# Routing's tail in other PSUM banks, with bias products and unread products placed in TensorE's pauses and the combination weights transposed behind the first gather

**Profile.** One profiled execution on the slowest core, in us unless ns is written; L12 is line 12 of the kernel. 1 busy time (PEld: TensorE's weight loads), 2 busy tenths in 40 slices (PEclk: granted clock), 3 DMA queues, 4 the chain that ended last, 5 costly groups with the idle time before them and its releaser, 6 DMA issues.

```text
span 1356.0 us, 14231 instructions
## 1 busy us (share of the span) xinstructions
PE 1271.3 (94%) x5600; PEld 534.0 (39%) x5600; DVE 352.4 (26%) x618; ACT 216.1 (16%) x357; POOL 27.9 (2%) x74
## 2 busy tenths in 40 slices
PE   4999999999879999999999999999999999999995
PEld 1445588778433333333333332233223222232321
DVE  2557787231331211121112111121111111111112
ACT  3156731120110100010001000011000000010001
POOL 2000000000000000000000000000000000000000
PEclk9899999999979999999999999999999999999999
DMA  9632569788269589999999999999999999999994
GB/s 351 225 106 93 174 219 384 258 337 301 87 252 394 234 326 421 421 421 421 422 421 421 421 421 421 421 420 421 422 421 421 421 421 421 421 421 421 421 421 200
DMA packets 98290, 476.05 MB, mean 351 GB/s; under 512 B 8912, under 2 KB 42896, under 8 KB 46000
## 3 DMA queue, kind: packets, MB, share of 16 engines
q1 hardware_dynamic: 93840, 455.82, 83.1%
q0 software_dynamic: 2848, 18.88, 3.6%
q10 hardware_dynamic: 1536, 0.46, 0.2%
HBM read 474.07 MB, written 1.05 MB: 350 GB/s over the span
## 4 chain that ended last, share of the span: by engine, by line
PE 53%; SPq 20%; DMA 16%; ACT 4%; DVE 4%; issue 2%; DVEq 0%; ACTq 0%
SPq L374 19%; PE bank L693 17%; DMA arena<-in_exp_w 12%; PE bank L705 11%; PE bank L608 9%; DMA arena<-in_w_in 3%; PE bank L675 3%; PE bank L716 3%; PE bank L597 2%; PE bank L539 2%; PE bank L740 1%; PE bank L752 1%; PE bank L570 1%; PE bank L683 1%; ACT arena L858 1%
## 5 line engine op out<-in xcount | busy, mean ns | idle before, releaser
L693 PE MATMUL bank<-arena,temps 128*64 128x512 f32 x2112 | 476.1, 597 | 32.1 <-DMA arena<-in_exp_w 31.7
L693 PEld LDWEIGHTS bank<-arena,temps 128*64 128x64 f32 x2112 | 142.4, 136 | 363.5 <-issue 263.1
L705 PE MATMUL bank<-arena,temps 128*64 128x512 f32 x1056 | 233.9, 595 | 0.7 <-DVE temps L1337 0.6
L1330 DVE TENSOR_SCALAR temps<-bank 128x512 f32<-128x512 f32 x33 | 22.8, 691 | 717.3 <-PE bank L693 717.3
L705 PEld LDWEIGHTS bank<-arena,temps 128*64 128x64 f32 x1056 | 72.9, 137 | 138.3 <-issue 132.0
L608 PE MATMUL bank<-arena 128*128 128x256 f32 x512 | 111.6, 379 | 3.4 <-DMA arena<-in_w_in 3.3
L946 ACT ACTIVATE temps<-temps 128x512 f32<-128x512 f32 x33 | 20.8, 629 | 543.2 <-DVE temps L1330 543.2
L608 PEld LDWEIGHTS bank<-arena 128*128 128x128 f32 x512 | 97.1, 190 | 19.0 <-issue 6.1
L675 PE MATMUL bank<-vtokb,hot 128*64 128x512 f32 x264 | 67.3, 632 | 0.0
L716 PE MATMUL bank<-temps,hot 64*128 64x512 f32 x264 | 65.6, 615 | 0.8 <-ACT temps L952 0.8
L597 PE MATMUL bank<-arena 128*128 128x512 f32 x128 | 58.4, 615 | 2.7 <-DMA arena<-in_w_in 2.7
(11 more groups left out here) (242 smaller groups left out, 784.8 us busy)
## 6 DMA issues: line engine op xcount, KB each, us to landing
arena<-in_exp_w SPq DMA_DIRECT2D x384, 1024.0 KB, 26.3
arena<-in_w_in SPq DMA_DIRECT2D x20, 1024.0 KB, 6.3
arena<-in_w_mod POOLq DMA_DIRECT2D x16, 1024.0 KB, 8.0
arena<-in_w_mod SPq DMA_DIRECT2D x8, 1024.0 KB, 15.9
arena<-in_w_pool_proj SPq DMA_DIRECT2D x4, 1024.0 KB, 5.5
arena<-in_w_rnn_proj SPq DMA_DIRECT2D x4, 1024.0 KB, 6.6
arena<-in_w_out SPq DMA_DIRECT2D x4, 1024.0 KB, 10.5
arena<-in_lru_wa SPq DMA_DIRECT2D x8, 256.0 KB, 3.3
```

What stands on the lines that cost most here:

```text
L693: last = mm(psum[4 + q][h * SLOTS:(h + 1) * SLOTS, :], xg[:, k // 4, k % 4, :], wslot[s][:, q, h * HALF:(h + 1) * HALF], start=False, stop ...
L705: last = mm(psum[6][h * SLOTS:(h + 1) * SLOTS, :], actT[:, k // 4, k % 4, :], wslot[s][:, kk, h * HALF:(h + 1) * HALF], start=(k == 0), st ...
L1330: v.tensor_scalar(glu, psum[4][:, :], LIMIT, None, ALU.min).then_inc(glu_ready, 1)
```

**Starting point.**

| what | value |
|---|---|
| time, median of 3 | 1357.57 us (1357.53 to 1358.22) |
| the profiled execution's own time | 1357.71 us |
| its span in the profile | 1356.0 us |
| mean granted TensorE clock | 0.986 |
| TensorE matmul busy | 1271.3 us (94%) |
| VectorE busy | 352.4 us (26%) |
| ScalarE busy | 216.1 us (16%) |
| bytes moved by DMA, mean rate | 476.05 MB, 351 GB/s |
| chain of waits by engine | PE 53%, SP queue 20%, DMA 16%, ACT 4%, DVE 4% |

**Task.**

```python
def moe(h, w_r, b_r, w1, b1, w2, b2):
    logits = (h @ w_r + b_r).astype(jnp.float32)
    top_v, top_i = lax.top_k(logits, TOP_K)
    top_w = jax.nn.softmax(top_v, axis=-1)
    comb = jnp.einsum('nk,nke->ne', top_w, jax.nn.one_hot(top_i, N_EXPERTS, dtype=jnp.float32)).astype(h.dtype)
    out = jnp.zeros_like(h)
    for e in range(N_EXPERTS):
        z = h @ w1[e] + b1[e]
        glu = jnp.minimum(z[:, :D_FF], SWIGLU_LIMIT)
        lin = jnp.clip(z[:, D_FF:], -SWIGLU_LIMIT, SWIGLU_LIMIT)
        act = glu * jax.nn.sigmoid(SWIGLU_ALPHA * glu) * (lin + 1)
        out = out + comb[:, e:e + 1] * (act @ w2[e] + b2[e])
    return out
```

**Modification.** The second half of the jobs' tail moves to other banks (`vt` 2 and 3 to banks 0 and 1, `lg` 1 to 7, both `rk` to 6), so that banks 4 and 5 are free from the first half on. There the bias products of item 0 now run, ahead of `vt` 2; the first item leaves them out later. Eight products of `ones` by `slotno`, 128x512, are added, whose results nothing reads: six before `vt` 2 waits for its tokens, one at the start of `lg` 1, one at the start of `rk` 1. The transposes of the combination weights are no longer a job ahead of the first gather; they come behind the first gather and its token transposes, in bank 0, with semaphores of their own. The first token transposes go through bank 1.

```diff
--- before.py
+++ after.py
@@ -29,6 +29,7 @@
 TOPK = 4
 SLOTS = 64
 MORE = 16
+FILL = (6, 1, 1)
 CPI = 12
 TWICE = 2
 NP = E + 1
@@ -84,7 +85,6 @@
     plan += [("rp", c, "V") for c in range(4)]
     for t in range(TT):
         plan += [("vt", 2 * t, "A"), ("vt", 2 * t + 1, "V"), ("lg", t, "V"), ("rk", t, "V")]
-    plan += [("ct", 0, "V")]
     return plan
 
 
@@ -232,6 +232,7 @@
             sem(n) for n in ("mod_used", "mod_turned", "gm_done", "uT_act", "uT_dve"))
         modrow_ready, coef_read, wo_landed, wo_done = (
             sem(n) for n in ("modrow_ready", "coef_read", "wo_landed", "wo_done"))
+        ct_done, ct_read = sem("ct_done"), sem("ct_read")
         brow_landed, rows_ready = sem("brow_landed"), sem("rows_ready")
         bsel_ready, xgt_ready, xT_done, xg_ready = sem("bsel_ready"), sem("xgt_ready"), sem("xT_done"), sem("xg_ready")
         actT_done, actT_ready = sem("actT_done"), sem("actT_ready")
@@ -272,8 +273,15 @@
             read_at.append((reader, reads[reader]))
         JOBS = len(read_at)
 
+        TAIL_BANK = {("rk", 0): 6, ("vt", 2): 0, ("vt", 3): 1, ("lg", 1): 7, ("rk", 1): 6}
+        BANK_AFTER = {("rk", 0): ("vt", 1), ("lg", 1): ("lg", 0), ("rk", 1): ("rk", 0)}
+
         def bank_of(kind, n):
-            return psum[4 + number[kind, n] % 4]
+            return psum[TAIL_BANK.get((kind, n), 4 + number[kind, n] % 4)]
+
+        def read_of(kind, n):
+            reader, count = read_at[number[kind, n]]
+            return (read_act if reader == "A" else read_dve), count
 
         def cols(w, c):
 
@@ -516,9 +524,15 @@
             mm = nc.tensor.matmul
             job = [0]
 
-            def start_job():
+            def start_job(kind, n):
 
                 m = job[0]
+                if (kind, n) in TAIL_BANK:
+                    if (kind, n) in BANK_AFTER:
+                        pe.wait_ge(*read_of(*BANK_AFTER[kind, n]))
+                    else:
+                        pe.wait_ge(v_ready, 1)
+                    return bank_of(kind, n)
                 if m >= 4:
                     reader, count = read_at[m - 4]
                     pe.wait_ge(read_act if reader == "A" else read_dve, count)
@@ -540,6 +554,30 @@
                               wo_w[k // 2][:, k % 2, h * HALF:(h + 1) * HALF], start=(k == 0), stop=(k == KT - 1))
                 if k1 == KT:
                     last.then_inc(wo_done, 1)
+
+            def fill(b, n):
+
+                for _ in range(n):
+                    mm(b[:, :], ones[:, :], slotno[:, :], start=True, stop=True)
+
+            def first_bias():
+
+                pe.wait_ge(late_landed, 16 * 6)
+                pe.wait_ge(bsel_ready, 1)
+                pe.wait_ge(*read_of("vt", 0))
+                bank_read(4)
+                bias_products()
+
+            def bias_products():
+
+                for q in range(4):
+                    h = q % 2
+                    r = slice(q * E, (q + 1) * E)
+                    mm(psum[4 + q // 2][h * SLOTS:(h + 1) * SLOTS, :], bselq[r, q, :], b1r[r, :], start=True, stop=False)
+
+            def bank_read(b):
+
+                pe.wait_ge(*read_of(*max((key for key in number if bank_of(*key) is psum[b]), key=lambda key: number[key])))
 
             def mod_columns(k0, k1):
 
@@ -580,7 +618,7 @@
                     for j in range(4):
                         last = nc.tensor.transpose(psum[1][:, j * P:(j + 1) * P], modrow[:, j * P:(j + 1) * P], ident[:, :])
                     last.then_inc(mod_turned, 1)
-                b = start_job()
+                b = start_job(kind, n)
                 if kind == "vec":
                     nc.tensor.transpose(b[:, 0:P], vstage[:, 0:P], ident[:, :])
                     end_job(nc.tensor.transpose(b[:, P:P + 64], vstage[0:64, P:2 * P], ident[0:64, 0:64]))
@@ -631,6 +669,9 @@
                         wo(0, 1)
                         wo(1, 0)
                         wo(1, 1, 0, 2)
+                    if n == 2:
+                        first_bias()
+                        fill(psum[0], FILL[0])
                     pe.wait_ge(v_ready, t + 1)
                     for j in range(4):
                         k = 4 * q + j
@@ -640,6 +681,8 @@
                     if n == 0:
                         wo(1, 1, 2, 6)
                         pe.wait_ge(late_landed, 16 * 6)
+                    if n == 1:
+                        fill(b, FILL[1])
                     pe.wait_ge(read_act, read_at[number["vt", 2 * n]][1])
                     pe.wait_ge(read_dve, read_at[number["vt", 2 * n + 1]][1])
                     for k in range(KT):
@@ -651,21 +694,20 @@
                     pe.wait_ge(mask_ready, 1)
                     end_job(mm(b[:, 0:E], upper[:, :], mask[:, 0, :], start=True, stop=True))
                 elif kind == "rk":
+                    fill(b, FILL[2])
                     mm(b[:, 0:E], ones[:, :], mask[:, 0, :], start=True, stop=False)
                     pe.wait_ge(mask_ready, 2)
                     mm(b[:, 0:E], upper[:, :], mask[:, 1, :], start=False, stop=True)
                     mm(b[:, E:2 * E], ones[:, :], mask[:, 0, :], start=True, stop=False)
                     end_job(mm(b[:, E:2 * E], ones[:, :], mask[:, 1, :], start=False, stop=True))
-                elif kind == "ct":
-                    pe.wait_ge(comb_ready, 1)
-                    for t in range(TT):
-                        last = nc.tensor.transpose(b[0:E, t * P:(t + 1) * P], comb_v[:, t, :], ident[:, :])
-                    end_job(last)
-
-            def bank_read(b):
-
-                reader, count = read_at[max(n for n in range(JOBS) if 4 + n % 4 == b)]
-                pe.wait_ge(read_act if reader == "A" else read_dve, count)
+
+            def turn_weights():
+
+                pe.wait_ge(comb_ready, 1)
+                pe.wait_ge(*read_of("vt", 2))
+                for t in range(TT):
+                    last = nc.tensor.transpose(psum[0][0:E, t * P:(t + 1) * P], comb_v[:, t, :], ident[:, :])
+                last.then_inc(ct_done, 1)
 
             def gather(n):
 
@@ -679,8 +721,9 @@
             def turn_tokens(n):
 
                 pe.wait_ge(xgt_ready, n + 1)
+                b = psum[1] if isinstance(n, int) and n == 0 else psum[4]
                 for j in range(4):
-                    last = nc.tensor.transpose(psum[4][:, j * P:(j + 1) * P], xgt[:, j * P:(j + 1) * P], ident[:, :])
+                    last = nc.tensor.transpose(b[:, j * P:(j + 1) * P], xgt[:, j * P:(j + 1) * P], ident[:, :])
                 last.then_inc(xT_done, 1)
 
             def first_map(i):
@@ -719,7 +762,7 @@
 
             def bias_rows():
 
-                pe.wait_ge(read_dve, read_at[number["ct", 0]][1])
+                pe.wait_ge(ct_read, 1)
                 pe.wait_ge(b2_landed, 16)
                 for t in range(TT):
                     for half in range(2):
@@ -729,15 +772,9 @@
             def item(i, first=False, last=False):
                 pe.wait_ge(bsel_ready, i + 1)
                 pe.wait_ge(xg_ready, i + 1)
-                if first:
-                    pe.wait_ge(late_landed, 16 * 6)
-                    bank_read(5)
-                else:
+                if not first:
                     pe.wait_ge(gt_ready, i)
-                for q in range(4):
-                    h = q % 2
-                    r = slice(q * E, (q + 1) * E)
-                    mm(psum[4 + q // 2][h * SLOTS:(h + 1) * SLOTS, :], bselq[r, q, :], b1r[r, :], start=True, stop=False)
+                    bias_products()
                 first_map(i)
                 if first:
                     bias_rows()
@@ -762,9 +799,9 @@
 
             bank_read(6)
             gather(0)
-            bank_read(4)
+            pe.wait_ge(*read_of("vt", 3))
             turn_tokens(0)
-
+            turn_weights()
             pe.wait_ge(table_ready, 1)
             bank_read(7)
             for q in range(2):
@@ -939,7 +976,8 @@
                 act.wait_ge(gather_done, n + 1)
                 a.activation(xgt, psum[6][:, :], ACT.Copy).then_inc(xgt_ready, 1)
                 act.wait_ge(xT_done, n + 1)
-                a.activation(xg, psum[4][:, :].rearrange("p (j h c) -> p h j c", j=4, h=2), ACT.Copy).then_inc(xg_ready, 1)
+                b = psum[1] if isinstance(n, int) and n == 0 else psum[4]
+                a.activation(xg, b[:, :].rearrange("p (j h c) -> p h j c", j=4, h=2), ACT.Copy).then_inc(xg_ready, 1)
 
             def item(i, last=False):
                 act.wait_ge(glu_ready, i + 1)
@@ -1296,8 +1334,8 @@
                                              vals[0:MORE, :], ALU.is_equal, ALU.mult)
             link(ins)
             v.tensor_reduce(tabf, look, AX.X, ALU.add).then_inc(table_ready, 1)
-            b = job_of("ct", 0)
-            v.tensor_copy(combT, b[0:E, 0:SEQ]).then_inc(read_dve, 1)
+            dve.wait_ge(ct_done, 1)
+            v.tensor_copy(combT, psum[0][0:E, 0:SEQ]).then_inc(ct_read, 1)
```

(1 more changed line is left out.)

**Predicted.** Bounds: the table of items with the bias products behind it, then the expert weight stream. Terms: 3.3 us up to the table plus 1.6 behind it, 4.9, less a little for the clock: 1353.0 us, range 1349.8 to 1356.2.

**Outcome.** The edit hardly moved the run time (-0.49%).

The changed kernel takes 1352.35 us in the median of five runs (1350.18 to 1353.30), against 1358.22 us for the kernel before beside it (five runs, 1357.53 to 1360.17). The ratio is 0.9951 with a 95% interval of 0.9936 to 0.9965, so the change makes the kernel 0.35 to 0.64% faster. The profiled execution took 1350.40 us and spans 1348.7 us, 7.3 us under the span of before.

The account below looks back on a forecast made before the run.

Parts of the forecast that it names:

- The clock in the pause: TensorE's 6.27 us wait before the second half's transposes: clock is 0.50 there; bias and unread products should hold it up.
- The way to a slower kernel: In the pause: fill fails to hold the clock, runs past the tokens' arrival, delays transposes; 1359 us, chance of slower 0.06.
- The saving of 3.3 us up to the table: Second half's tail: transposes save about 0.9 us, logits 1.7, rank products about 0.7; the table comes 3.3 us earlier.
- The bias products and six unread ones fill more than half of the pause and end before the tokens come: In TensorE's 6.27 us pause: these products take over half of it and finish before the second half's tokens arrive.
- The gather at full rate: Item 0's gather: full clock, with the weights' transposes off its path, brings gathered tokens forward by over 3.3 us.
- The 1.6 us saved behind the table: Between table and item 0's first map: no more waiting for bias products and gathered tokens, together about 1.6 us.
- A clock that may fall ahead of the first map: Thin stretch before item 0's first map: the clock may fall there, so a little of the gain was taken back.
- The 0.3 us taken back: Allowance off the 4.9 us sum, for a clock that may fall in the thin stretch before item 0's first map.
- The way to the end: From item 0 through the weight stream, which stands still until item 3 frees a slot: earlier start arrives in full.

**Why the prediction was right, and where its steps were off.**

The prediction was 1353.0 us (1349.8 to 1356.2); 1352.35 us was measured. **The main cause:** the start of expert item 0 came 5.2 us earlier, item 3's 5.1 us, and the weight stream carried this to the end (5.3 us in the profiles). Two things made it earlier. Unread products in TensorE's pause kept its clock up, and so the ranks and the table of items came 3.2 us earlier. The new order took the bias products and the wait for the gathered tokens from behind that table, a further 2.0 us.

**The clock in the pause: right.** Before, TensorE waited 6.27 us for the second half's tokens; the granted clock fell from 1.00 to 0.50, the lower of its levels of 1.2 and 2.4 GHz. The second half's logits took 3.59 us against 1.87 us for the first half's. With the pause filled the clock read 1.00 there and the logits took 1.94 us. The Trainium skill ("TensorE: Matmul & The Clock Gate", section "HAM oscillation — how this bites in real kernels") describes matmuls that run at half rate behind a wait in which the engine idles; this trace agrees. With the unread products taken out and the rest of the change kept, the logits were back at 3.59 us and the time at 0.9979 of before (0.9964 to 0.9993), against 0.9951 for the whole change. So the bias products alone (1.09 us of work) do not hold the clock, and the new order is not the whole gain. The way to a slower kernel, that the unread products would not hold the clock, did not come about.

**The saving of 3.3 us up to the table: right.** It was 3.22 us: 0.93 up to the copied transposes, 1.66 in the logits, 0.63 in the rank products.

**"The bias products and six unread ones fill more than half of the pause and end before the tokens come": too low.** The prediction took the six products for shorter than they are. With the bias products they took 6.4 us, all of the pause, and by the profile ended 0.25 us after VectorE's last step on the tokens. They cost nothing: the transposes of the tokens started 0.08 us behind that step, against 0.16 us before. A seventh, by an estimate from the 0.90 us that one took here, would have delayed them by most of its length.

**"The gather at full rate": wrong, and without effect.** The clock fell at 379 us, behind waits of 0.66 and 0.83 us around the rank products, and the gather took 3.35 us (3.68 before). The table still came last: the gathered tokens were done at 384.3 us and the table at 385.8 us. That is so because the transposes of the combination weights moved. With them back ahead of the gather, and all else kept, the tokens came last, item 0 started 1.3 us later, and the time was 0.9973 of before (0.9960 to 0.9986); this interval overlaps that of the whole change (0.9936 to 0.9965).

**The 1.6 us saved behind the table: mis-sized.** It was 2.0 us: from the table to the first map it took 2.27 us before and 0.30 us after. The term left out the time up to the products that move the table, 0.4 us before; TensorE was then still at the transposes of the gathered tokens. With the unread products taken out, the new order gave the same: 0.31 us from the table to the first map. How the 2.0 us divide between the early bias products and the later transposes of the combination weights was not measured one by one.

**The two parts together.** The ranks and the table came 3.2 us earlier by the unread products, and the way from the table to item 0 became 2.0 us shorter by the new order: 5.2 us. The new order alone moved item 0 by 2.02 us (time 0.9979 of before, 0.9964 to 0.9993). The unread products alone moved it by only 1.87 us (time 0.9978 of before, 0.9966 to 0.9991), though table and gathered tokens both came 3.2 us earlier up to the transposes of these tokens. What was lost is the clock behind the table: it read 0.50 there, where the kernel before had come back to 1.00, so the transposes took 1.09 us instead of 0.63 and the bias products 1.98 instead of 1.09, together the missing 1.36 us. The new order takes both off that place, and so the two parts together bring 1.3 us more than the sum of what each brings alone. This surplus is read from single profiles. In the times, 0.21% and 0.22% against 0.49% for both, it lies inside the intervals.

**A clock that may fall ahead of the first map: it fell again under its start, and this was offset.** The first map took 15.65 us instead of 13.95, and the next gather 1.94 us instead of 3.55, as the kernel before had its half-rate stretch there. The 0.3 us taken back for this were not needed in this profile.

**The way to the end: right.** Counted from the rank product ahead of the pause, item 0's first map came 5.19 us earlier, item 3's 5.14, and the end 5.32. DMA stood still until item 3 freed a slot, and resumed between 474 and 476 us instead of between 480 and 482 us. When item 0 was put off by 15.2 us with twenty unread products, the time grew by 1.14% of 1358 us, 15.5 us (uncertain by some 3.6 us, an estimate from the two intervals). The stream of weights has no slack that would swallow this. What the step leaves out is the clock inside item 0: with only the six products of the pause, item 0 started 4.5 us earlier than before in the profile, but much of it ran at half clock, and item 3 started only 0.2 us earlier. The median of that kernel's twelve runs still was 0.9959 of before (0.9946 to 0.9971), and its profiled execution was 3.6 us above it, so this loss differs from one execution to the next. From item 3 on, all profiles took 876.9 to 877.6 us where the last second map ran at full clock, and 879.0 to 879.4 us where it did not.

The profiled spans differ by 7.3 us, of which 2.0 came before the change acts. How far the median difference of 5.9 us, and the 6.7 us of the ratio, hold such luck too is open; both agree with 5.3 us within the interval.

**What to carry to other kernels.**

Where a wait on TensorE is long enough to bring its clock down, look at what runs behind it on the path. If that is many small products, filling the wait with useful products first and unread ones after can pay, but measure how long one takes (here 0.90 us each in float32) and end where the wait ends: four more products in a later pause ran 1.5 us past its end and cost more than they gained. Where two branches meet, look at both, and move ahead what stands behind the one that binds. And find the place behind which a stream never stops (here item 3's first map): a microsecond gained there arrives, however little it is of the whole, but one gained further ahead can be lost again on the way.

**What the runs showed of the hardware.**

The clock also fell while TensorE was busy without a gap. Windows of the kernel before; the first figure behind the window's length is TensorE's busy time, the third from the end the granted clock:

```profile
400.00:410.00 10.00, 10.00 (x41) 3.56 (x38) 2.02 (x3) 0.63 (x1) 0.00 (x0) 1.00 0.98 406
411.00:412.00 1.00, 1.00 (x4) 0.25 (x4) 0.00 (x0) 0.00 (x0) 0.00 (x0) 0.50 0.98 418
412.00:414.00 2.00, 2.00 (x6) 0.24 (x2) 0.00 (x0) 0.00 (x0) 0.00 (x0) 0.50 1.01 426
```

In the 3.7 us ahead of the fall it had run products that use 32 of its 128 rows, after 14 us of products that use all. With four more products ahead of the table the same place fell again; in the changed kernel it did not. What decides this is open. The Trainium skill ("TensorE: Matmul & The Clock Gate", section "Why this matters for your kernels") names the idle gap between bursts as what brings the rate down; here a stretch with no gap lost it as well.

The last item's second map took 7.09 us in four profiles (before, after, the unread products alone, only the six) and 8.65 to 8.78 us in the four others, from a stretch at half clock behind the last waits for weights. This and the clock under the block of 64 products at 36 us (27.70 us in three profiles, 29.31 to 30.68 in the others) move single executions by 2 to 3 us each, which is as much as each part of the change brings. Parts of this size are best read from a zero inside the trace, next to where they act.
